# First attention with logits in parts of 1024 columns, one more pipeline step, and the root mean square divided out in the output stage

## The diff under test

In stage a a part has up to 1024 columns, so a map has at most two; the ring has three buffers of 1024 and one transpose buffer is left. The difference is taken 1024 columns at a time. Transposes run two steps behind the logits and the product with v three, alternating by groups of four tiles; there are three buffers for the first map's probabilities. Outputs have eight slots and are transposed, scaled by the gain and stored four blocks at a time within the loop, not yet divided by their root mean square. The square sums are kept; the band stage turns them into factors at its start, and the output stage multiplies the gates of all eight chunks by a widened factor instead of four.

```diff
-        prob = [[st.sb(f"prob{b}{m}", [P, SEQ]) for m in range(2)] for b in range(2)]
+        PART = 2 * BLK
+        prob = [[st.sb(f"prob{m}{b}", [P, SEQ]) for b in range(3 - m)] for m in range(2)]
-        out = st.sb("out", [P, A_HEADS * TILES, P])
+        SLOTS = 2 * TPB
+        out = st.sb("out", [P, SLOTS, P])
-        RING = 5
-        logits = [st.ps(f"logits{i}", [P, BLK]) for i in range(RING)]
-        turned = [st.ps(f"turned{i}", [P, BLK]) for i in range(2)]
+        RING = 3
+        logits = [st.ps(f"logits{i}", [P, PART]) for i in range(RING)]
+        turned = st.ps("turned", [P, BLK])
...
-                cuts = list(range(n, 0, -TPB))[::-1]
...
+                last = min(n, PART // P)
+                for at, tiles in [(0, n - last)] * (n > last) + [(n - last, last)]:
...
+            for n in range(G // TPB):
+                h, r = divmod(n, NBLK)
+                sp.wait_ge(out_left, n + 1)
+                sp.dma_start(scr["ot"][h * P:(h + 1) * P, r * BLK:(r + 1) * BLK], out_t[:, n % 2, :]).then_inc(stored[n % 2], 16)
...
-            for g in range(G + 2):
-                for k in range(NBLK if g < G else 0):
-                    qk(g, 0, k)
-                for k in range(NBLK if g >= 2 else 0):
-                    pv(g - 2, k)
-                for k in range(NBLK if g < G else 0):
-                    qk(g, 1, k)
-                for k in range(NBLK if 1 <= g <= G else 0):
-                    transposes(g - 1, k)
...
+            for g in range(G + 5):
+                if g < G:
+                    qk(g, 0)
+                if g >= 4 and (g - 4) % TPB == TPB - 1:
+                    out_transposes((g - 4) // TPB)
+                for k in range(NBLK):
+                    if k == 2 and g < G:
+                        qk(g, 1)
+                    if 2 <= g < G + 2:
+                        transposes(g - 2, k)
+                    if 3 <= g < G + 3:
+                        pv(g - 3, k)
...
-            for g in range(G):
-                nc.vector.tensor_scalar(out[:, g, :], out[:, g, :], inv[:, g:g + 1], None, ALU.mult).then_inc(norm_done, 1)
...
-            for g in range(G + 3):
+            for g in range(G + 5):
+                if g >= 4 and (g - 4) % TPB == TPB - 1:
+                    out_leaves((g - 4) // TPB)
+                for k in range(2 if 2 <= g < G + 2 else 0):
+                    leave(g - 2, k)
                 if g < G:
                     exponentials(g, 0)
-                if 1 <= g <= G:
-                    leave(g - 1)
+                for k in range(2, NBLK if 2 <= g < G + 2 else 2):
+                    leave(g - 2, k)
                 if g < G:
                     exponentials(g, 1)
...
+            if ssq is not None:                      # band stage
+                nc.vector.tensor_scalar(mean[:, :, :], ssq[:, :, :], 1.0 / P, EPS, ALU.mult, ALU.add).then_inc(mean_done, 1)
+                dve.wait_ge(root_done, 1)
+                link(nc.vector.reciprocal(rms[:, :, :], root[:, :, :]))
+                sharpen(nc, link, rms[:, :, :], mean[:, :, :], root[:, :, :])
...
-                g = g_sb[:, t // TPB % 2, RAW:KC, tokens]
+                g = g_sb[:, t // TPB % 2, :, tokens]
                 nc.vector.tensor_tensor(g, g, spread[:, :, :], ALU.mult).then_inc(scaled, 1)
...
-                for c in range(KC - RAW):
-                    last = nc.tensor.transpose(spread[:, c, :], wide[:, t % 2, 2 * c:2 * c + 2, :], keep["ident"][:, :])
+                for c in range(KC):
+                    last = nc.tensor.transpose(spread[:, c, :], wide[:, t % 2, c, :], keep["ident"][:, :])
```

More of the change, by code:

```diff
@@ L531, in skewed, with diff_attn @@
     return bass.AP(tensor=one.tensor, offset=one.offset, ap=[[ROW - 1, P], [P * ROW, heads], [1, NEAR]])
-def diff_attn(nc, before, keep, scr):
+def diff_attn(nc, before, keep, scr, ssq):
     with ExitStack() as ctx:
@@ L542, in diff_attn @@
         v_sb = st.sb("v", [P, 2, TILES, P])
-        bias = st.sb("bias", [P, A_HEADS, BLK])
-        prob = [[st.sb(f"prob{b}{m}", [P, SEQ]) for m in range(2)] for b in range(2)]
+        PART = 2 * BLK
+        bias = st.sb("bias", [P, A_HEADS, PART])
+        prob = [[st.sb(f"prob{m}{b}", [P, SEQ]) for b in range(3 - m)] for m in range(2)]
         prob_t = st.sb("prob_t", [P, 2, SEQ])
-        out = st.sb("out", [P, A_HEADS * TILES, P])
+        SLOTS = 2 * TPB
+        out = st.sb("out", [P, SLOTS, P])
+        out_t = st.sb("out_t", [P, 2, BLK])
         square = st.sb("square", [P, P])
-        ssq, mean, root, inv = (st.sb(x, [P, A_HEADS * TILES]) for x in ("ssq", "mean", "root", "inv"))
-        part_max = st.sb("part_max", [P, 2, 4])
+        part_max = st.sb("part_max", [P, 2])
         neg_max = st.sb("neg_max", [P, 4])
-        part_sum = st.sb("part_sum", [P, 2, 2, 4])
+        part_sum = st.sb("part_sum", [P, 2, 2, 2])
         row_sum = st.sb("row_sum", [P, 2])
-        inv_sum = st.sb("inv_sum", [P, 4, 2])
+        inv_sum = st.sb("inv_sum", [P, 8, 2])
         ratio = st.sb("ratio", [P, 1])
-        RING = 5
-        logits = [st.ps(f"logits{i}", [P, BLK]) for i in range(RING)]
-        turned = [st.ps(f"turned{i}", [P, BLK]) for i in range(2)]
+        RING = 3
+        logits = [st.ps(f"logits{i}", [P, PART]) for i in range(RING)]
+        turned = st.ps("turned", [P, BLK])
         o_ps = st.ps("o", [P, P])
@@ L562, in diff_attn @@
             st.sem(x) for x in ("qk_done", "max_done", "exp_done", "diff_done", "turned_done", "prob_t_done", "pv_done", "out_done", "sq_done"))
-        mean_done, root_done, norm_done, norm_turned, norm_out, stored = (
-            st.sem(x) for x in ("mean_done", "root_done", "norm_done", "norm_turned", "norm_out", "stored"))
+        out_turned, out_left = (st.sem(x) for x in ("out_turned", "out_left"))
+        stored = st.sems("stored", 2)
         LOADS = 13
         steps = [(h, i) for h in range(A_HEADS) for i in range(TILES)]
+        G = len(steps)
         parts = {}
@@ L573, in diff_attn @@
                 n = i + 1
-                cuts = list(range(n, 0, -TPB))[::-1]
[L575 to L578, removed]
+                last = min(n, PART // P)
+                parts[g, m] = []
+                for at, tiles in [(0, n - last)] * (n > last) + [(n - last, last)]:
+                    parts[g, m].append((part, at, tiles))
                     part += 1
-        turns = {}
-        group = 0
+        turns, diffs = {}, {}
+        group = pieces = 0
         for g, (h, i) in enumerate(steps):
-            turns[g] = []
+            turns[g], diffs[g] = [], []
             for at in range(0, i + 1, TPB):
@@ L587, in diff_attn @@
                 group += 1
-        G = len(steps)
+            for at in range(0, i + 1, 2 * TPB):
+                diffs[g].append((pieces, at, min(2 * TPB, i + 1 - at)))
+                pieces += 1
         block = ctx.enter_context(nc.Block())
@@ L603, in _, with load @@
         def _(sp):
-            for h in range(A_HEADS):
+            def load(h):
                 b = h % 2
-                if h >= 2:
-                    sp.wait_ge(pv_done, TILES * (h - 1))
                 for n in range(NBLK):
                     cols = slice(n * BLK, (n + 1) * BLK)
-                    loaded = head_loaded[b][n]
                     load_map(sp, h, 0, n)
@@ L616, in _ @@
                     sp.dma_start(v_sb[:, b, n * TPB:(n + 1) * TPB, :],
[L617 to L622, removed]
+                                 scr["v0_a"][cols, h * P:(h + 1) * P].rearrange("(t p) c -> p t c", p=P)).then_inc(head_loaded[b][n], 16)
+            load(0)
+            load(1)
+            for n in range(G // TPB):
+                h, r = divmod(n, NBLK)
+                sp.wait_ge(out_left, n + 1)
+                sp.dma_start(scr["ot"][h * P:(h + 1) * P, r * BLK:(r + 1) * BLK], out_t[:, n % 2, :]).then_inc(stored[n % 2], 16)
+                if r == NBLK - 1 and h + 2 < A_HEADS:
+                    sp.wait_ge(pv_done, TILES * (h + 1))
+                    load(h + 2)
+            for b in range(2):
+                sp.wait_ge(stored[b], 16 * (G // TPB // 2))
         @block.gpsimd
@@ L626, in _, with qk, turned_free @@
             st.clear_before(pool)
-            nc.gpsimd.memset(bias[:, :, 0:BLK - NEAR], 0.0).then_inc(mask_set, 1)
+            nc.gpsimd.memset(bias[:, :, 0:PART - NEAR], 0.0).then_inc(mask_set, 1)
+            pool.wait_ge(mask_set, 1)
             pool.wait_ge(bias_loaded, 16)
-            nc.gpsimd.memset(bias[0:HD, :, BLK - HD:BLK], MASKED).then_inc(mask_set, 1)
+            nc.gpsimd.memset(bias[0:HD, :, PART - HD:PART], MASKED).then_inc(mask_set, 1)
+            pool.wait_ge(mask_set, 2)
         @block.tensor
         def _(pe):
-            def qk(g, m, k):
+            def qk(g, m):
                 h, i = steps[g]
-                if k >= len(parts[g, m]):
-                    return
-                if m == 0 and k == 0 and i % TPB == 0:
+                if m == 0 and i % TPB == 0:
```

(145 more changed lines are left out.)

13 lines of the change are left out of this document (3 added, 10 removed).

## What the kernel has to compute

```python
def diff_attention(q, k, v, bias_table, lam_p, subln_g, lam_init):
    # q, k: 4 heads x 2 maps x 64; v: 4 heads x 128
    lam = jnp.exp(jnp.sum(lp[0] * lp[1])) - jnp.exp(jnp.sum(lp[2] * lp[3])) + lam_init
    def block(args):                       # 128 queries
        s = jnp.einsum('bhmqd,bhmkd->bhmqk', qi, k) * ATTN_SCALE + bias
        p = jax.nn.softmax(jnp.where(allowed, s, -jnp.inf), axis=-1)
        attn = p[:, :, 0] - lam * p[:, :, 1]
        return jnp.einsum('bhqk,bhkd->bhqd', attn.astype(v.dtype), v)
    ...
    o = rms_norm(o, subln_g) * (1.0 - lam_init)
    return o.reshape(bsz, seq, A_WIDTH)
...
mixed = jnp.concatenate([a_out * jax.nn.silu(ag), b_out * jax.nn.silu(bg)], axis=-1)
x = x + mixed @ w_out_even[i]
```

## Baseline

| | before |
|---|---|
| median of 3 runs | 2861.34 us |
| profiled execution, its own time | 2860.1 us |
| its span | 2858.4 us |
| PE busy | 2621.1 us (92%) |
| DVE busy | 1139.9 us (40%) |
| ACT busy | 996.7 us (35%) |
| POOL busy | 310.4 us (11%) |

### Its profile

One profiled execution on the slowest core, in us unless ns is written; L12 is line 12 of the kernel. 1 busy time (PEld: TensorE's weight loads), 2 busy tenths in 40 slices (PEclk: granted clock), 3 DMA queues, 4 the chain that ended last, 5 costly groups with the idle time before them and its releaser, 6 DMA issues. The chain is left out here.

```text
span 2858.4 us, 44070 instructions
## 1 busy us (share of the span) xinstructions
PE 2621.1 (92%) x16264; PEld 2229.2 (78%) x16264; DVE 1139.9 (40%) x2817; ACT 996.7 (35%) x2421; POOL 310.4 (11%) x199
## 2 busy tenths in 40 slices
PE   5999999978888875979979999999996999999898
PEld 4788888976676764768768888888996888888687
DVE  6411111108889874745531111111011555555465
ACT  4211111007777764622131111111002777777121
POOL 1121212100000003000012112122100001100100
PEclk9999999999999997989989999999998999999999
DMA  5344512129414018766463344222226677773652
GB/s 176 120 137 140 162 63 85 50 71 182 93 25 91 1 60 210 182 213 234 156 205 126 112 126 125 85 77 77 64 46 134 154 167 167 165 177 90 195 209 79
DMA packets 237932, 359.53 MB, mean 126 GB/s; under 512 B 59604, under 2 KB 136832, under 8 KB 237232
## 3 DMA queue, kind: packets, MB, share of 16 engines
q1 hardware_dynamic: 222800, 309.33, 39.1%
q0 software_dynamic: 11104, 41.95, 5.1%
q10 hardware_dynamic: 3840, 5.77, 0.9%
HBM read 223.75 MB, written 138.70 MB: 127 GB/s over the span
## 5 line engine op out<-in xcount | busy, mean ns | idle before, releaser
L520 PE MATMUL p_acc<-p_h_hi,p_w_hi 128*128 128x512 f32 x1440 | 564.4, 392 | 16.4 <-DVE p_h_lo L464 16.4
L520 PE MATMUL p_acc<-p_h_lo,p_w_hi 128*128 128x512 f32 x1440 | 561.3, 390 | 0.0
L520 PE MATMUL p_acc<-p_h_hi,p_w_lo 128*128 128x512 f32 x1440 | 561.1, 390 | 0.0
L520 PEld LDWEIGHTS p_acc<-p_h_hi,p_w_hi 128*128 128x128 f32 x1440 | 270.9, 188 | 74.9 <-DVE p_h_lo L464 19.7
L520 PEld LDWEIGHTS p_acc<-p_h_hi,p_w_lo 128*128 128x128 f32 x1440 | 270.8, 188 | 56.6
L520 PEld LDWEIGHTS p_acc<-p_h_lo,p_w_hi 128*128 128x128 f32 x1440 | 271.0, 188 | 55.2
L1089 DVE CUSTOM_DVE_ANT_0 c_logits<-c_logits,c_bias 128x640 f32<-128x640 f32 (+4 forms) x256 | 185.7, 761 | 221.8 <-PE c_logits L1020 210.7
L235 DVE SCALAR_TENSOR_TENSOR p_lo_out<-p_acc,p_hi_out 128x512 fp32r<-128x512 f32 x116 | 80.1, 691 | 486.2 <-ACT p_hi_out L219 486.1
L219 ACT ACTIVATE p_hi_out<-p_acc 128x512 fp32r<-128x512 f32 x116 | 69.4, 598 | 510.6 <-PE p_acc L520 495.6
L1118 ACT ACTIVATE c_prob<-c_logits,c_neg_max 128x640 f32<-128x640 f32 (+4 forms) x256 | 185.2, 727 | 130.8 <-DVE c_neg_max L1089 105.9
L517 PE MATMUL p_acc<-p_w_hi,p_h_lo 128*128 128x256 f32 (+1 forms) x768 | 224.0, 292 | 0.0
(11 more groups left out here) (152 smaller groups left out, 3996.6 us busy)
## 6 DMA issues: line engine op xcount, KB each, us to landing
scr_qh<-p_hi_out SPq DMA_DIRECT2D x116, 256.0 KB, 2.5
scr_ql<-p_lo_out SPq DMA_DIRECT2D x116, 256.0 KB, 2.9
scr_gt<-p_f_out SPq DMA_DIRECT2D x128, 128.0 KB, 1.9
p_w_raw<-in_w_in_odd POOLq DMA_DIRECT2D x16, 1024.0 KB, 6.7
c_k<-scr_qh SPq DMA_DIRECT2D x60, 256.0 KB, 8.0
c_k<-scr_ql SPq DMA_DIRECT2D x60, 256.0 KB, 10.0
o_o<-scr_ot SPq DMA_DIRECT2D x6, 2048.0 KB, 8.6
o_g<-scr_gt SPq DMA_DIRECT2D x6, 2048.0 KB, 13.9
```

The costliest lines, as they stand in the source:

```text
L520: last = nc.tensor.matmul(acc[v % 4][:, :], wt[:, half, c * n + cc * P:c * n + (cc + 1) * P], ht[:, c, b * BLK:(b + 1) * BLK], **flags)
```

## A guess before measuring

It took TensorE and VectorE to share the first attention's limit, and TensorE to bound the output stage. From 2861 us, 15 off the loop, 17 off the tail and 10 added in the output stage gave 2839 us, range 2812 to 2862.

## Timing with the edit

Slower: a run takes 0.74% more time than it did.

The changed kernel takes 2882.51 us (median of 4 runs, 2879.03 to 2889.82) against 2863.78 us for the kernel before on the same chip. The ratio is 1.0074, with an interval of 1.0061 to 1.0087, so it is slower by about 21 us. The profiled execution took 2884.47 us, with a span of 2882.8 us.

What follows compares the result with a forecast made beforehand.

Steps and rivals of the forecast that it cites:

- What bounds the loop: First attention: TensorE and VectorE share the limit, VectorE busy 46.16 of 50 us in short rows, TensorE 44.40 in long.
- the 39 us that the forecast had counted: VectorE in the first attention: fewer reductions (19 us), no combining of partial maxima (some 10), fewer difference halves (about 10).
- the loop 15 us shorter net: First attention's loop: lighter VectorE and earlier differences, less new waits and output transposes, taken to save 15 us net.
- new waits: First attention's loop: one transpose buffer and three big logits buffers add waits, not sized separately but within the net 15 us.
- The 34.5 us: TensorE's idle time before weight loads for transposes of probabilities, until VectorE's difference was done; claimed to mostly go.
- The counter-case: Long rows: waits for exponentials and the single transpose buffer add 30 us, giving about 2875 us; slower given 0.08.
- The tail: From VectorE's last output to the next stage's first load: 23.3 us, about 6 remaining, so 17 us saved.
- The output stage: Output stage, bound by TensorE: the change doubles 61 spread transposes that cost 9.9 us, adding 10 us.
- The output transposes in the loop: First attention's loop: TensorE takes in the output transposes, at about 10 us.

## Afterwards

### Why the prediction was wrong

The forecast was 2839 us, 2812 to 2862, and the changed kernel took 2882.51. The main cause is how the change splits PSUM. It gives six of eight banks to three logits buffers of 1024 columns and leaves one transpose buffer, and both halves of that make TensorE wait. The kernel took 1.0074 of the time before. With parts of 512 in six single banks and still one transpose buffer it took 1.0034 (2872.21 us). With five logits buffers of 512 columns and two for transposes, everything else of the change kept, it took 0.9978 (2857.02 us), and the loop was 402.2 us against 403.0 before the change and 431.1 after. So the split and the parts it is made for hold the whole loss: about 11 us with the large buffers and about 16 with the missing transpose buffer, against a gain of about 6 us from the rest.

- **What bounds the loop.** The forecast said that TensorE and VectorE share the limit and that TensorE is nowhere full. The second half was right, but it took the idle time for something that a lighter VectorE would give back. Over the loop VectorE was busy 343.7 us before and 307.3 after, 36 us less and close to the 39 us that the forecast had counted; the loop got 28.1 us longer. With six single banks and one transpose buffer, large parts in place of parts of 512 took VectorE from 334.8 to 308.0 us, and the loop only from 426.5 to 421.6.
- **The step that failed: the loop 15 us shorter net.** The forecast named new waits for the one transpose buffer and the three large logits buffers, and took them to be smaller than what VectorE would give back. The loop got 28.1 us longer (403.0 to 431.1). The 34.5 us that the transposes' weight loads waited for the difference did go, to 1.0 us, but they were no gain. In the run with the deeper pipeline and the old split the loop was 402.2 us, and with the old order, the old split and the new output handling 402.5. Depth, order and larger difference pieces together moved the loop by nothing that shows. The waits came back elsewhere on TensorE: ahead of the transposes' weight loads it was idle 14.1 us in the first of these runs and 51.6 in the second, ahead of the logits' weight loads 101.0 and 64.6, most of it for exponentials (73.7 and 39.8 us). The new split and its large parts then lengthened the loop from 402.2 to 431.1 us.
- **The counter-case, named and priced too unlikely.** It said that the second part of a map must wait for an exponential and that the single transpose buffer serializes TensorE with ScalarE, at 1 us in each of the 48 steps above four tiles, for about 2875 us. Its own terms, 48 us on top of the forecast, give 2887. Both mechanisms were there, and the time was 2882.51 us, but the loss was not spread over these steps: 22.4 of the loop's 28.1 us lie in the 16 steps of nine to twelve tiles (107.1 to 129.5 us), and those of five to eight and of thirteen to sixteen took within 1 us of before. Apart the two mechanisms measured as follows. Handing out the six banks one by one, with large parts kept, took 1.0025 (2870.26 us), so blocking a pair of banks with a small part costs about 14 us. One transpose buffer in place of two cost 15 us in the new order and 45 us in the old one (2901.41 against 2856.56 us).
- **No way out by the other split.** Large parts with five single banks and two transpose buffers took 2912.52 us: the logits then waited 80.2 us. Of the splits tried, large parts lost least on six banks, and these leave no second transpose buffer.
- **The tail.** Forecast as 17 us saved, measured 18.7 (23.3 to 4.7 us). This was right.
- **The output stage.** Forecast as 10 us lost, for twice as many transposes of the factors. These went from 9.9 to 18.4 us of TensorE. In the profiles the stretch from its first product to the first logits of the last attention grew by 5.9 us in the changed kernel, and by 5.0 to 16.8 us in the six other kernels, all of which have the new output stage. The sign and the rough size were right; the scatter is not explained.
- **The output transposes in the loop.** Forecast as 10 us of TensorE's time. With the old order and two transpose buffers around them the loop took 402.5 us against 403.0, so there they fit into idle time, and the new output handling alone made the kernel 0.9982 of before. On the one buffer of the changed kernel they add waits: 14.5 us of TensorE's idle time ahead of the transposes of the probabilities end with a copy of turned outputs.

The Trainium skill, in "PSUM — Partial Sum Buffer", section "Specifications (TRN2)", gives eight banks of 512 FP32 values per partition, which is the budget that the change redistributes. In its section "PSUM bank collisions raise a hardware error" it asks for a semaphore guard by bank and quadrant, or simply by bank, so that two engines are never on one bank at once. By that rule one transpose buffer means strict turns, and the trace agrees: in the run with one buffer and the old order, four transposes took 0.60 us, ScalarE's copy 0.60 us, and TensorE was idle 0.79 us between two groups. In "Trainium Kernel Development and Optimization", section "Best Practices", the Trainium skill says that consistent bubbles can mean that SBUF or PSUM ran out. The trace agrees: TensorE's logits waited for exponentials 38 times and 37.9 us in the changed kernel, 18.1 us before, and 77.9 us with five banks for large parts.

It stays open how the loss of the large buffers and that of the single transpose buffer divide when both act at once, since each changes what the other costs.

### What to carry to other kernels

Before making tiles larger to save fixed costs, count the PSUM banks: a second buffer between TensorE and the engine that empties it can be worth more (15 to 45 us here) than the instructions saved on engines that do not bound the loop. A ring of fixed large slots loses depth when a small tile takes one; check the steps that mix small tiles with large ones, which lost most here. A long serial tail is the safer gain: 18.7 us went here, close to the 17 read from its timeline.

### What the runs showed of the hardware

Busy time of TensorE is no measure of speed here. Over the loop of each kernel, busy us of PE, PEld, DVE, ACT, POOL with counts, then clock, DMA share and GB/s, for the old order with the old PSUM split and the new output handling:

```profile
647.35:1050.24 402.89, 356.93 (x2332) 287.49 (x2332) 341.55 (x912) 307.75 (x941) 0.00 (x0) 0.99 0.37 78
```

the deeper pipeline with the old PSUM split:

```profile
652.00:1054.57 402.57, 363.44 (x2332) 289.63 (x2332) 334.40 (x848) 305.48 (x941) 0.00 (x0) 0.99 0.35 76
```

the old order with one transpose buffer:

```profile
648.56:1103.70 455.14, 368.87 (x2332) 303.50 (x2332) 343.50 (x912) 310.52 (x941) 0.00 (x0) 0.96 0.33 69
```

and the changed kernel:

```profile
654.09:1085.51 431.42, 361.08 (x2332) 304.91 (x2332) 307.29 (x640) 279.62 (x685) 0.00 (x0) 0.97 0.34 71
```

All four run the same 2332 matmuls. The second has 6.5 us more of busy TensorE than the first in a loop of the same length. The changed kernel has 4.2 us more than the first, and its loop is 28.5 us longer: most of that is idle time, 70.3 us against 46.0. The granted clock, in the column after POOL, is 0.99 over the loop in the three kernels with two transpose buffers and parts of 512, where TensorE was idle 39 to 52 us, and 0.96 to 0.97 in the five others, where it was idle 66 to 87 us. So TensorE held the upper of its two levels for less of the loop where it waited more. What that share of slower clock adds to the waits was not separated.
